# First MLP product with two plain row tiles and fifteen Strassen pairs, in another order

### What is the reference?

```python
D_MODEL, D_FF = 1024, 4096          # 1024 prompt rows + 8*4 sample rows = 1056 rows
def finish_layer(x, pool_out, attn_out, w_out, ln2, w_ff1, w_ff2):
    h = x + einsum('bte,ed->btd', concatenate([pool_out, attn_out], -1), w_out)
    a = square(relu(einsum('btd,df->btf', rmsnorm(h, ln2), w_ff1)))   # <- here
    return h + einsum('btf,fd->btd', a, w_ff2)
```

### What does the change do?

Two plain row tiles instead of four and fifteen pairs instead of fourteen. The products of a pair come in the order P1, P2, P7, P6, P5, P4, P3, with the banks turning in a ring of four pairs of banks. The half sums are made kind by kind (all four blocks of T3, then T2, T1, T4), and each product waits for its own kind; before, P7 of the first pair waited for all. Their work is interleaved anew with read-outs, squares and the first weight sums. GpSimd and SyncE follow that order: the second product of the MLP has its first weights loaded once the last weight sum of the last pair is done (`7 * NPR`), because the fifteenth pair uses the buffers the fourteenth did not. Semaphore counts follow. The diff, cut to what orders the work:

```diff
-    NPR = (DFF // P - FG) // 2
-    PRODS = ["P1", "P7", "P6", "P5", "P2", "P4", "P3"]
-    QUADS = {"P5": (0, 1, 1), "P2": (1, 0, 0), "P4": (2, 1, 0), "P3": (3, 0, 1)}
+    FU = 2
+    N_DN = N_FF + FU
+    NPR = (DFF // P - FU) // 2
+    PRODS = ["P1", "P2", "P7", "P6", "P5", "P4", "P3"]
+    QUADS = {"P2": (0, 0, 0), "P5": (1, 1, 1), "P4": (2, 1, 0), "P3": (3, 0, 1)}
...
-        first_tiles = [(0, 0), (0, 1), (1, 0), (0, 2), (1, 1), (1, 2), (2, 1), (2, 2), (2, 0), (3, 1), (3, 2), (3, 0)]
...
         for i, g in first_tiles:
             take(("up", i, g), 3 * (i % 2) + g)
-        bp, yp, xp_, dp = (6, 7), (1, 2), (4, 5), (0, 3)
+        pairs = ((6, 7), (0, 1), (2, 3), (4, 5))
         for pr in range(NPR):
-            for name, pair in zip(PRODS, (bp, yp, xp_, dp, bp, dp, bp)):
+            for i, name in enumerate(PRODS):
                 for s in range(2):
-                    take((name, pr, s), pair[s])
-            bp, yp, dp = yp, dp, bp
+                    take((name, pr, s), pairs[(7 * pr + i) % 4][s])
...
-            for i in range(2, FG):
-                up_load(0, i, N_FF, 0)
             for pr in range(NPR):
                 if pr == 0:
-                    sp.wait_ge(s_wlo, N_FF + FG)
+                    sp.wait_ge(s_wlo, N_DN)
                 elif pr == 1:
-                    wait_full(sp, ("up", 2, 0))
-                    wait_full(sp, ("up", 3, 0))
+                    wait_full(sp, ("up", 0, 2))
+                    wait_full(sp, ("up", 1, 0))
                 else:
                     sp.wait_ge(s_slo, 7 * (pr - 1))
...
-            sp.wait_ge(s_slo, 7 * (NPR - 1))
+            sp.wait_ge(s_slo, 7 * NPR)
...
                 nc.gpsimd.tensor_tensor(a21, a11, a21, ALU.subtract).then_inc(s_ws_, 1)
                 sum_low(pr, 0, a11)
-                sum_low(pr, 1, a21)
-                pool.wait_ge(s_slo, 7 * pr + 2)
+                sum_low(pr, 1, a12)
+                sum_low(pr, 2, a21)
+                pool.wait_ge(s_slo, 7 * pr + 3)
                 nc.gpsimd.tensor_tensor(a21, a22, a21, ALU.subtract).then_inc(s_ws_, 1)
                 pool.wait_ge(s_ws_, 4 * pr + 2)
                 nc.gpsimd.tensor_tensor(a11, a21, a11, ALU.add).then_inc(s_ws_, 1)
-                sum_low(pr, 2, a21)
+                sum_low(pr, 3, a21)
                 pool.wait_ge(s_ws_, 4 * pr + 3)
-                pool.wait_ge(s_slo, 7 * pr + 3)
+                pool.wait_ge(s_slo, 7 * pr + 4)
                 nc.gpsimd.tensor_tensor(a21, a12, a21, ALU.subtract).then_inc(s_ws_, 1)
-                sum_low(pr, 3, a11)
-                sum_low(pr, 4, a12)
+                sum_low(pr, 4, a11)
                 sum_low(pr, 5, a22)
                 sum_low(pr, 6, a21)
...
-            def half_high(k):
-
-                for i, n in enumerate(("T3", "T1", "T2", "T4")):
-                    act.wait_ge(s_tf, 4 * k + i + 1)
+            def half_high(n):
+
+                for k in range(HK):
+                    act.wait_ge(s_tf, HK * ("T3", "T2", "T1", "T4").index(n) + k + 1)
                     nc.scalar.activation(t_hi[n][:, k, :], t_f[n][:, k, :], ACT.Copy).then_inc(s_th, 1)
...
                 if blk >= 4:
                     wait_full(act, (PRODS[(blk - 4) % 7], (blk - 4) // 7, 1))
                 else:
-                    wait_full(act, ("up", 3, 2))
+                    wait_full(act, ("up", 1, 2))
                 c = slice(HT + P * (blk % 4), HT + P * (blk % 4) + P)
-                part, half, sums = ((0, 0, 0), (1, 0, 1), (1, 0, 2), (0, 0, 3), (0, 1, 0), (1, 1, 0), (1, 0, 4))[i]
+                part, half, sums = ((0, 0, 0), (0, 1, 0), (1, 0, 1), (1, 0, 2), (0, 0, 3), (1, 1, 0), (1, 0, 4))[i]
...
             for k in range(HK):
                 half_gain(k)
             h_spread(2)
-            w_high(N_FF + 2, ("up", 0, 2))
+            sum_high(0)
+            sum_high(1)
+            half_high("T3")
+            half_high("T2")
             for q in range(3):
                 square(q)
-            half_high(0)
-            half_high(1)
+            sum_high(2)
+            sum_high(3)
             square(3)
+            half_high("T1")
+            half_high("T4")
             square(4)
-            w_high(N_FF + 3, ("up", 1, 2))
             square(5)
-            half_high(2)
-            half_high(3)
-            for q in range(6, 9):
-                square(q)
-            for blk in range(4):
-                sum_high(blk)
-            for q in range(9, 12):
-                square(q)
             for n in range(7 * NPR):
                 pr, name = n // 7, PRODS[n % 7]
                 if n + 4 < 7 * NPR:
                     sum_high(n + 4)
                 if name == "P1":
                     if pr:
-                        act.wait_ge(s_cmb, 10 * pr - 4)
+                        act.wait_ge(s_cmb, 10 * pr - 7)
...
-            def half_sums(k):
-
-                dve.wait_ge(s_t12, k + 1)
-                t12, a, b_ = t_f["T4"][:, k, :], g2[:, k:k + 1], g2[:, HK + k:HK + k + 1]
-                nc.vector.scalar_tensor_tensor(t_f["T3"][:, k, :], acc[:, HK + k, HT:T], b_, t12, ALU.mult, ALU.subtract).then_inc(s_tf, 1)
-                nc.vector.scalar_tensor_tensor(t_f["T1"][:, k, :], acc[:, k, 0:HT], a, t12, ALU.mult, ALU.subtract).then_inc(s_tf, 1)
-                dve.wait_ge(s_tf, 4 * k + 1)
-                nc.vector.scalar_tensor_tensor(t_f["T2"][:, k, :], acc[:, k, 0:HT], a, t_f["T3"][:, k, :], ALU.mult, ALU.add).then_inc(s_tf, 1)
-                dve.wait_ge(s_tf, 4 * k + 3)
-                nc.vector.scalar_tensor_tensor(t12, acc[:, HK + k, 0:HT], b_, t_f["T2"][:, k, :], ALU.mult, ALU.subtract).then_inc(s_tf, 1)
-
-            def half_low(k):
-
-                for i, n in enumerate(("T3", "T1", "T2", "T4")):
-                    dve.wait_ge(s_th, 4 * k + i + 1)
+            def half_sum(n):
+
+                for k in range(HK):
+                    t12, a, b_ = t_f["T4"][:, k, :], g2[:, k:k + 1], g2[:, HK + k:HK + k + 1]
+                    if n == "T3":
+                        dve.wait_ge(s_t12, k + 1)
+                    if n in ("T2", "T4"):
+                        dve.wait_ge(s_tf, HK * (0 if n == "T2" else 2) + k + 1)
+                    x, half, s_, y, op = {"T3": (HK + k, (HT, T), b_, t12, ALU.subtract),
+                                          "T2": (k, (0, HT), a, t_f["T3"][:, k, :], ALU.add),
+                                          "T1": (k, (0, HT), a, t12, ALU.subtract),
+                                          "T4": (HK + k, (0, HT), b_, t_f["T2"][:, k, :], ALU.subtract)}[n]
+                    nc.vector.scalar_tensor_tensor(t_f[n][:, k, :], acc[:, x, half[0]:half[1]], s_, y, ALU.mult,
+                                                   op).then_inc(s_tf, 1)
+
+            def half_low(n):
...
-            half_sums(0)
+            half_sum("T3")
+            half_sum("T2")
             for q in range(3):
                 first_out(q)
-            half_sums(1)
-            for q in range(3, 6):
-                first_out(q)
-            half_sums(2)
-            half_low(0)
-            half_sums(3)
-            first_out(6)
-            half_low(1)
-            first_out(7)
-            half_low(2)
-            first_out(8)
-            half_low(3)
-            for q in range(9, 12):
-                first_out(q)
+            half_low("T3")
+            first_out(3)
+            half_sum("T1")
+            half_sum("T4")
+            first_out(4)
+            half_low("T2")
+            first_out(5)
+            half_low("T1")
+            half_low("T4")
             for pr in range(NPR):
-                for name in PRODS[2:]:
+                for name in PRODS[1:]:
...
-                if (i, g) == (1, 0):
+                if (i, g) == (1, 1):
...
                 if (i, g) == (0, 2):
                     root_T(2)
             for pr in range(NPR):
                 for i in range(7):
-                    if pr == 0 and i == 1:
-                        pe.wait_ge(s_tl, 4 * HK)
+                    if pr == 0 and 2 <= i <= 5:
+                        pe.wait_ge(s_tl, (i - 1) * HK)
                     product(pr, i)
...
```

More of the change, by code:

```diff
@@ L255, in hymba_pool_dsa_step @@
         assert 2 * HS + 4 * AQ + D * 4 + 2 * TG[0][1] * 4 <= A_W - A_V and 9 * SB + NT * P * 4 <= 6 * WB
-        act_high = (N_FF + 2, N_FF + 3, N_FF + FG + 1,)
+        act_high = (N_DN + 1,)
         small = [A_S]
@@ L411, in hymba_pool_dsa_step @@
         take(("R", 2), 7)
-        first_tiles = [(0, 0), (0, 1), (1, 0), (0, 2), (1, 1), (1, 2), (2, 1), (2, 2), (2, 0), (3, 1), (3, 2), (3, 0)]
+        first_tiles = [(0, 0), (0, 1), (1, 1), (0, 2), (1, 2), (1, 0)]
         sq_order = [x for m in range(KM, KC) for g in range(3) for x in ((m - KM, g), (m, g))]
@@ L699, in _ @@
                 for c in range(2):
-                    i = FG + 2 * pr + c
+                    i = FU + 2 * pr + c
                     k = 2 * (pr % 2) + c
@@ L704, in stored_upto @@
             def stored_upto(n):
```

(46 more changed lines are left out.)

### What does the profiler show before the change?

One profiled execution on the slowest core, in us unless ns is written; L12 is line 12 of the kernel. 1 busy time (PEld: TensorE's weight loads), 2 busy tenths in 40 slices (PEclk: granted clock), 3 DMA queues, 4 the chain that ended last, 5 costly groups with the idle time before them and its releaser, 6 DMA issues.

```text
span 1318.0 us, 25942 instructions
## 1 busy us (share of the span) xinstructions
PE 1280.1 (97%) x10008; PEld 1182.2 (90%) x10008; DVE 825.0 (63%) x1711; ACT 592.9 (45%) x1099; POOL 474.7 (36%) x555
## 2 busy tenths in 40 slices
PE   5999999999999999999999999999999999999898
PEld 4958999996666899878999999999999999999897
DVE  6368998777986222216944343443546979879975
ACT  6445788736877322324633333333412322333344
POOL 5433985451431221222276776766620000000300
PEclk9999999998999999999999999999999999999999
DMA  6340113310001777693233232332480340603003
GB/s 196 80 107 17 49 42 113 98 49 1 1 1 35 251 234 227 198 318 120 71 125 104 92 122 80 126 112 84 151 304 1 98 162 28 205 30 120 11 0 132
DMA packets 140288, 141.72 MB, mean 108 GB/s; under 512 B 20888, under 2 KB 98840, under 8 KB 140159
## 3 DMA queue, kind: packets, MB, share of 16 engines
q1 hardware_dynamic: 121669, 116.31, 28.0%
q10 hardware_dynamic: 17842, 21.94, 4.6%
q0 software_dynamic: 656, 1.84, 0.6%
HBM read 111.87 MB, written 26.50 MB: 105 GB/s over the span
## 4 chain that ended last, share of the span: by engine, by line
PE 81%; DVE 7%; ACT 2%; issue 1%; DVEq 0%; ACTq 0%
PE bank L2362 73%; PE bank L2553 3%; PE bank L2652 2%; DVE junk L1813 1%; PE bank L2607 1%; ACT sjunk L1215 1%; PE bank L2410 1%; DVE ao_lo L2184 0%; DVE hl_lo L2170 0%; DVE cc_lo L1893 0%; DVE a L2201 0%; DVE hid_lo L2163 0%; PE bank L2579 0%; PE bank L2906 0%; DVE bo_lo L2184 0%
## 5 line engine op out<-in xcount | busy, mean ns | idle before, releaser
L2362 PE MATMUL bank<-bo_hi,ao_hi 128*128 128x264 f32 x672 | 191.2, 285 | 2.2 <-DVE ao_lo L2184 2.2
L2362 PE MATMUL bank<-bo_hi,ao_lo 128*128 128x264 f32 x672 | 190.8, 284 | 0.0
L2362 PE MATMUL bank<-bo_lo,ao_hi 128*128 128x264 f32 x672 | 190.5, 283 | 0.0
L2362 PE MATMUL bank<-xn_hi,w_hi 128*128 128x384 f32 (+1 forms) x456 | 150.6, 330 | 0.0
L2362 PE MATMUL bank<-xn_lo,w_hi 128*128 128x384 f32 (+1 forms) x456 | 147.4, 323 | 0.0
L2362 PE MATMUL bank<-xn_hi,w_lo 128*128 128x384 f32 (+1 forms) x456 | 146.9, 322 | 0.0
L792 POOL TENSOR_TENSOR w_hi<-w_raw,zero 128x256 fp32r<-128x256 f32 x108 | 68.7, 636 | 199.7 <-PE bank L2362 182.5
L2362 PEld LDWEIGHTS bank<-bo_hi,ao_hi 128*128 128x128 f32 x672 | 126.3, 188 | 2.5 <-DVE ao_lo L2184 2.5
L2362 PE MATMUL bank<-hi_T,hn_hi 128*128 128x264 f32 x448 | 127.5, 285 | 0.0
L2362 PE MATMUL bank<-lo_T,hn_hi 128*128 128x264 f32 x448 | 127.0, 283 | 0.0
L2362 PE MATMUL bank<-hi_T,hn_lo 128*128 128x264 f32 x448 | 126.8, 283 | 0.0
(11 more groups left out here) (322 smaller groups left out, 3486.0 us busy)
## 6 DMA issues: line engine op xcount, KB each, us to landing
page<-in_cache_k_dram SPq DMA_DIRECT2D x64, 256.0 KB, 3.5
page<-in_cache_v_dram SPq DMA_DIRECT2D x64, 256.0 KB, 3.5
hidden_dram<-stg ACTq DMA_DIRECT2D x56, 264.0 KB, 2.0
b<-hidden_dram SPq DMA_DIRECT2D x12, 1056.0 KB, 6.5
a<-in_w_ff_dram SPq DMA_DIRECT2D x12, 1024.0 KB, 5.3
w_raw<-in_w_ff_dram SPq DMA_DIRECT2D x22, 512.0 KB, 5.1
w_raw<-in_w_in_dram SPq DMA_DIRECT2D x18, 512.0 KB, 3.6
wr<-in_w_ff_dram SPq DMA_DIRECT2D x14, 512.0 KB, 4.7
```

Source lines behind the costliest of these rows:

```text
L2362: return nc.tensor.matmul(out, lhsT, rhs, start=start, stop=stop)
```

### How fast was the old version?

| what | before |
| --- | --- |
| time, median of 3 | 1315.53 us (1314.46 to 1318.92) |
| profiled execution: own time / span | 1319.92 / 1318.0 us |
| TensorE matmul busy | 97% of the span |
| VectorE / ScalarE / GpSimd busy | 63% / 45% / 36% |
| mean granted TensorE clock | 0.991 |
| first plain tile's first matmul | 612.2 us |
| ScalarE, eight high parts of half sums | 4.39 us |
| store of `stg` to DRAM, issue to landing | 2.0 us |

### What happened to the run time?

Change in run time: +1.1%.

The kernel became slower: 1330.57 us, median of 4 runs (1329.78 to 1331.19), against 1315.01 us before; the ratio is 1.011, 95% interval 1.0091 to 1.013, which is 15.6 us between the medians.

A forecast was written before the change was run, and what follows sets the result against it. The prediction took TensorE, its matmuls running back to back, to bound the kernel. It summed -2.8 + 6 + 1 to about +4.5 us on 1315.5, predicting 1320.0 us, range 1315.5 to 1324.0.

The forecast's parts named there:

- Two tiles out, one pair in: MLP product: two plain row tiles removed (23.2 us), one Strassen pair added (20.4 us), a pure gain of 2.8 us.
- TensorE waits half way through P7, for the bank of the last plain tile: First pair: VectorE frees bank 3 late, so TensorE stands about 4 to 6.5 us before half of P7.
- The store's wait: First pair: VectorE's fourth read-out waits for the first store, behind six ScalarE copies, 2 to 3 us more.
- The late loads at the end: End of product: last pair holds the next weights' buffers and hidden rows reload later, an estimate of 1 us.
- The strongest way to the other side: First pair: VectorE's queue runs shorter, bank 3 is free in time, 2.8 us stay, 1312.8 us; chance of faster 0.07.

### Why was the prediction right in kind and wrong in size?

The prediction said slower by 4.5 us (1320.0, range 1315.5 to 1324.0); the kernel took 1330.57 us, 15.6 us more than before. The side and the places were right, the sizes were not. (Its terms, -2.8, +6 and +1, add up to 4.2 and not 4.5, which decides nothing.)

- **Two tiles out, one pair in.** A gain of 2.8 us was forecast, from 23.2 us for two tiles and 20.4 for a pair. The pair cost 20.4 us wherever nothing held it up, and the fourteen pairs after the first took 285.2 us against 285.4. The stage of plain tiles shortened by 24.6 us rather than 23.2, since in the profiled execution before some ten of its matmuls ran 0.32 us apart instead of 0.18, at half clock. The gain is real; it is spent elsewhere.
- **TensorE waits half way through P7, for the bank of the last plain tile.** This was the main term, put at 4 to 6.5 us, and it is the step that failed in size. The kernel after waits 1.15 us ahead of P7 and 10.44 us at its second half. It is also the main cause of the measured outcome: the first pair took 34.3 us instead of 20.4, so 13.9 us were lost there and 5.1 at the end, against 4.2 gained by two plain tiles fewer and one pair more. Of the 13.9, 11.6 are the two waits and 1.3 the half clock behind them. The prediction let VectorE need 20.2 us from its first half sum to the sixth read-out, and 2 to 3 more for a store; it took 28.5. The difference lies in 5.0 us of wait for the store, 9.0 us for eight sums reckoned at 6.1, and 3.8 for four low parts reckoned at 2.55. That the queue is the cause was shown by reordering it alone: with T1 and T4 made during the wait for the store, the waits for read-outs fell from 11.6 to 4.9 us and the pair to 29.6 us.
- **The store's wait was put at half its size.** The prediction counted six copies on ScalarE ahead of the first store; the program has ten. It took the landing as undisturbed, at 2.0 us; the first store landed in 4.6 us, behind two weight loads of 512 KB that the shorter plain stage had moved to 1.6 and 1.2 us ahead of it. With 2.0 us the wait would have been 2.3 us, as forecast. That is worked out from the times; no run moved the loads alone.
- **GpSimd beside VectorE was left out.** With three of GpSimd's weight sums of the first pair cut to almost nothing, the same eight sums took 6.55 us instead of 9.00 and the long wait 7.97 us instead of 10.44. The Trainium skill, "SBUF — State Buffer", section "Who interferes with whom", says that a VectorE instruction with two SBUF inputs contends with a GpSimd instruction that reads SBUF. The runs agree: the half sums and low parts (two SBUF inputs) stretched, and the read-outs, which take one input from a bank, kept their 0.45 to 0.55 us.
- **The half clock was left out.** After the 10.44 us wait the next twelve matmuls of 264 columns ran 0.22 us apart instead of 0.12, which costs 1.3 us; at the end, after waits of 2.5 us and less, matmuls of 384 columns ran 0.32 us apart instead of 0.18. The granted clock fell to 0.51 over that stretch, which is the lower of the two levels, 1.2 instead of 2.4 GHz. The Trainium skill, "TensorE: Matmul & The Clock Gate", section "What's actually happening", states these two levels and that idleness throttles TensorE; the traces agree.
- **The late loads at the end.** They were named and put at 1 us; they cost 5.1 us in the profiled execution of the kernel after, and 3.6 to 3.8 in three other executions with the same end. The prediction saw that the last pair now sits in the buffers of the next weights, and that hidden rows are read back later, but gave an estimate with no row behind it. Moving the read-back ahead alone gave at most 2.0 us back and made the weights the last to arrive; with the first weight block loaded into a free buffer as well, the stretch returned from 12.5 to 7.4 us and the kernel took 1326.08 us.
- **The strongest way to the other side**, a VectorE queue shorter than counted, was the opposite of what happened. Even with VectorE's and ScalarE's orders mended in the first pair and both loads early, the kernel took 1321.94 us, ratio 1.0043 to before, and its MLP stretch 5.9 us more than before: VectorE was then busy for 32 us on end while fewer plain tiles covered it. Some 8 of these 32 us are its slowing beside GpSimd, by an estimate from the lengths that the same instructions have beside an idle GpSimd.

### What carries over to other kernels?

Work removed from the busiest engine is also cover removed from the others. Before cutting tiles ahead of a stage that needs prepared operands, add up each helper engine's queue from its first possible start to the operand needed, with instruction times taken from a stretch where the engines that slow it are at work, and compare it with when the busiest engine will arrive. See too which loads were tied to the end of the tiles that go: they move along, and a store that others wait for may now stand behind them. Where a chain of buffers turns by two, count at the far end too: one more round can put the last user into the buffer that the next stage wanted to fill early.

### What did the runs show of the hardware?

VectorE and GpSimd slowed each other by far more than was counted on. With T1 and T4 ahead of T3's low part and the squares first, four low parts of 128x528 took 6.86 us with GpSimd busy beside them, against 2.55 us in the kernel after with it idle. Which of the two pays differs. In the kernel after, two of GpSimd's low parts took 5.61 us while VectorE made eight of its own in 5.03 us, no slower than alone. Earlier in the same kernel both paid, GpSimd with 3.04 us for two and VectorE with 3.82 for four; with VectorE at read-outs from banks or idle, GpSimd's two took 2.57 us:

```profile
635.76 3.04 POOL L1034 TENSOR_TENSOR hn_lo<-w_raw,hn_hi 128x512 fp32r<-128x512 f32 x2 [11.94 <-ACT hn_hi L1488]
...
660.05 5.61 POOL L1034 TENSOR_TENSOR hn_lo<-w_raw,hn_hi 128x512 fp32r<-128x512 f32 x2 [8.34 <-ACT hn_hi L1488]
```

The cost of a wait of TensorE is not its length alone. A wait of 6.70 us was followed by 26 matmuls at half clock (2.6 us lost), one of 10.44 us by twelve (1.3 us lost), and waits of 10.4 and 10.5 us in two other runs by 18 and 14. So in these runs the loss behind a wait does not grow with it.

A store that the next step waits for is slowed by loads issued just ahead of it. The first store of 192 KB took 1.9 us from issue to landing with nothing in flight, and 4.6 us with two loads of 512 KB issued 1.6 and 1.2 us ahead of it.
